# Down-projection weights of the experts on ScalarE's DMA queue

**Profile.** The page is one execution under the profiler, slowest core; times in us unless marked ns, Lnnn a source line. Parts: engine busy times, 40 slices in busy tenths (PEclk is TensorE's granted clock), DMA queues, the critical chain, the costliest instruction groups (busy, mean ns, idle before and its releaser), DMA issues. The chain is left out here.

```text
span 1701.0 us, 17487 instructions
## 1 busy us (share of the span) xinstructions
PE 1370.7 (81%) x7088; PEld 617.2 (36%) x7088; DVE 505.8 (30%) x1015; ACT 258.4 (15%) x620; POOL 321.2 (19%) x339
## 2 busy tenths in 40 slices
PE   3999887979778878878847988896988788888882
PEld 3544576453222222222213455444322222222220
DVE  1134326233122122122223465323322222122123
ACT  1121323121000000000002315312000000000000
POOL 2011621001140113111001256500101110110100
PEclk9999979959999999999978999896999999999996
DMA  9822989238999999999978130013999999999994
GB/s 341 310 99 100 329 285 396 42 142 356 418 420 418 419 410 418 415 416 413 411 275 276 76 113 13 14 20 144 408 419 420 420 418 418 418 416 413 416 399 154
DMA packets 127673, 519.09 MB, mean 305 GB/s; under 512 B 25988, under 2 KB 31012, under 8 KB 111068
## 3 DMA queue, kind: packets, MB, share of 16 engines
q1 hardware_dynamic: 107832, 491.51, 72.6%
q0 software_dynamic: 11424, 13.23, 2.3%
q10 hardware_dynamic: 8336, 13.22, 2.2%
HBM read 515.96 MB, written 22.89 MB: 317 GB/s over the span
## 5 line engine op out<-in xcount | busy, mean ns | idle before, releaser
L2345 PE MATMUL ps<-ring,e_xT 128*64 128x512 f32 x2048 | 524.9, 660 | 162.6 <-DMA ring<-in_moe_w_up 159.9
L2345 PEld LDWEIGHTS ps<-ring,e_xT 128*64 128x64 f32 x2048 | 163.8, 149 | 473.8 <-issue 469.9
L2360 PE MATMUL ps<-ring,e_hidT 128*64 128x512 f32 x1024 | 233.7, 598 | 0.9 <-ACT e_hidT L2489 0.9
L2533 DVE TENSOR_SCALAR e_sig<-e_sig 128x256 f32<-128x256 f32 x64 | 19.1, 299 | 672.9 <-ACT e_sig L2494 672.9
L2401 POOL DMA_INDIRECT expert_rows<-e_y,plan_table x64 | 64.9, 1015 | 793.5 <-DVE e_y L2524 792.9
L2489 ACT COPY e_hidT<-ps 128x256 f32<-128x256 f32 x64 | 23.9, 373 | 652.6 <-PE ps L2352 652.6
L1035 PE MATMUL ps<-ring,hT 128*128 128x512 f32 (+1 forms) x288 | 116.6, 566 | 3.4 <-ACT hT L271 1.9
L2535 DVE RECIPROCAL e_sig<-e_sig 128x256 f32<-128x256 f32 x64 | 112.2, 1753 | 2.2
L2360 PEld LDWEIGHTS ps<-ring,e_hidT 128*64 128x64 f32 x1024 | 68.0, 136 | 119.4 <-issue 110.8
L2131 PE MATMUL ps<-ring,mixT 128*128 128x512 f32 x192 | 86.3, 609 | 1.7 <-PEq L1547 0.9
L1035 PE MATMUL ps<-ring,odd_hT 128*128 128x512 f32 (+1 forms) x192 | 82.2, 589 | 4.7 <-DVE odd_hT L275 4.7
(11 more groups left out here) (340 smaller groups left out, 1187.0 us busy)
## 6 DMA issues: line engine op xcount, KB each, us to landing
ring<-in_moe_w_gate SPq DMA_DIRECT2D x64, 2048.0 KB, 17.1
ring<-in_moe_w_up SPq DMA_DIRECT2D x64, 2048.0 KB, 21.6
ring<-in_moe_w_down SPq DMA_DIRECT2D x64, 2048.0 KB, 23.5
ring<-in_ada_w SPq DMA_DIRECT2D x24, 2048.0 KB, 13.5
ring<-in_even_w_in SPq DMA_DIRECT2D x5, 2048.0 KB, 19.2
ring<-in_odd_w_in SPq DMA_DIRECT2D x3, 2048.0 KB, 21.0
ring<-in_even_w_out SPq DMA_DIRECT2D x2, 2048.0 KB, 18.4
ring<-in_odd_w_out SPq DMA_DIRECT2D x2, 2048.0 KB, 17.7
```

Source lines behind the costliest of these rows:

```text
L2345: ins = nc.tensor.matmul(T.ps[f * BLK:(f + 1) * BLK, bank, :].rearrange("p (s n) -> p s n", s=2), mine, weights[:, :, c, f * (FF // 2):(f ...
L2360: ins = nc.tensor.matmul(T.ps[n * BLK:(n + 1) * BLK, bank, :], mine, weights[:, j, n * HALF:(n + 1) * HALF], start=(j == 0), stop=(j == FC ...
```

**Timings so far.**

- median of three runs: 1697.53 us
- profiled execution, time: 1702.82 us
- profiled execution, span: 1701.0 us
- TensorE matmul busy: 1370.7 us (81%)
- ScalarE busy: 258.4 us (15%)
- VectorE busy: 505.8 us (30%)
- queue q1, begun by SyncE: 491.51 MB, 72.6% of 16 engines
- queue q10: 13.22 MB, 2.2% of 16 engines

**Reference program.**

```python
def moe_experts(xt, expert_id, weight, w_gate, w_up, w_down):
    # w_gate, w_up: (32, 1024, 512); w_down: (32, 512, 1024), one set for each of the two layers
    ...  # tokens sorted into blocks by expert: xbuf, block_e
    def run(args):
        xb, e = args
        return (jax.nn.silu(xb @ w_gate[e]) * (xb @ w_up[e])) @ w_down[e]

    ybuf = lax.map(run, (xbuf, block_e)).reshape(cap, Dm)
    ...  # weighted and added back to the tokens
```

**Modification.** The down units of experts 1 to 31 of each layer are begun by ScalarE, on its own DMA queue; each waits for the same counter and the same value as before. ScalarE begins the down unit of expert e+1 at the end of its turn e, after the copy of the transposed tokens. SyncE passes over the down units that it has not begun by the start of the stage and begins the rest in the old order.

```diff
@@ -2372,6 +2372,10 @@
         @block.sync
         def _(sp):
+            while T.next_unit < first + 3 * N_EXP:
+                if T.units[T.next_unit][3] < 2:
+                    T.load_unit(sp, T.next_unit)
+                T.next_unit += 1
             T.load_until(sp, first + 3 * N_EXP + 2)
 
             def extra(i):
@@ -2495,6 +2499,8 @@
                 if e < N_EXP - 1:
                     act.wait_ge(turned.sem, turned.at(e + 2))
                     nc.scalar.copy(xT[:, 1 - s, :], T.ps[:, 0, :]).then_inc(turned_out.sem, turned_out.adds(1))
+                if e < N_EXP - 1:
+                    T.load_unit(act, down_unit(e + 1))
             for s in range(2):
                 act.wait_ge(stored[s].sem, stored[s].at(16 * N_EXP // 2))
             act.sem_inc(o["turn"].sem, 1)
```

**After the run.** Slower: a run takes 0.76% more time than it did.

| | before | after |
|---|---|---|
| median of seven runs | 1700.83 us (1696.08 to 1704.86) | 1714.44 us (1710.68 to 1718.22) |
| ratio, 95% interval | 1 | 1.0076 [1.0057, 1.0096] |
| profiled execution, time and span | 1702.82, 1701.0 us | 1716.54, 1714.7 us |
| mean granted TensorE clock | 0.911 | 0.895 |

The account below looks back on a forecast made before the run. The prediction took the weight stream, with full DMA engines, to bound the expert stages. Twice 4 to 10 us per layer made 8 to 20 us, taken as 12: 1709.5 us, range 1697 to 1722.

Parts of the forecast that it names:

- SyncE gains nothing by not standing behind the down slot: SyncE's weight loads: slots come free in the order of the units, so no gate or up load starts earlier; gain none.
- ScalarE's wait and issue cost nothing: ScalarE's turn: it reaches the new wait idle and the slot is free before its next work is due; cost none.
- the down units come early and the up units late: Expert weight stream: down units share the engines at once and come early; gate and up units, which TensorE awaits, come later.
- side clause: Expert stages: if down units get a smaller share than half, their own lateness costs instead, about 4 us.
- the bytes stay, the stream stays full and the cost comes once per layer: Layer's last up unit: one to two down units moved ahead of it, 5 to 10 us; bytes and full stream unchanged.
- it costs 4 to 10 us per layer: Both expert stages: twice 4 to 10 us is 8 to 20 us slower, taken as 12.
- two queues might fill the engines better: Expert stream of some 970 us: 1.5% gives back 14.5 us, ending about 1695 us; faster by over 0.3% given 0.13.

**Why the prediction was right, and where its reasons were not.**

The main cause: on a queue of their own the down units no longer arrive in the order in which TensorE needs the weights. It then waits for a unit that it would have had, frees ring slots later, and the stream of loads, which sets the pace of the expert stages, runs short. The change took 1714.44 us against 1700.83 (ratio 1.0076 [1.0057, 1.0096]). In the profiled executions the whole difference arises between the start of each expert stage and the gate/up matmuls of its last expert. For the same bytes within 0.4 MB (0.9 us) the changed kernel needed 7.8 and 5.8 us more in the two layers. With all loads moved to ScalarE but kept on one queue in the old order, the kernel took 1702.62 us against 1700.72 (ratio 1.0006 [0.9989, 1.0022]). With down units of another packet size, two queues cost 14.1 us over one.

**That SyncE gains nothing by not standing behind the down slot: right.** Slots come free in the order of the units. Before and after, a gate load goes out as soon as the gate/up matmuls that used its slot are over; after the change SyncE still waits for the same moment, and the loads aren't earlier. The Trainium skill, in "DMA: Bandwidth & Descriptors", section "Issuing engines are not separate DMA queues", says that starting DMAs from several engines saves only the time that the sequencer takes to begin them. The trace agrees as far as it goes: a down load took SyncE 0.38 us to begin, and the next gate slot came free only 9.6 us after that load had gone out.

**That ScalarE's wait and issue cost nothing: right.** The kernel with every load on ScalarE shows it: three times the waits and issues, and TensorE waited 81.7 and 79.6 us for up units in the two layers, against 81.0 and 79.0 us before.

**That the down units come early and the up units late: wrong for this change.** The prediction took the two queues to share the engines about evenly, and kept the other case, a small share for the down units, in a side clause. The side clause is what happened. Down units landed 27.7 us after their issue instead of 23.5, up units 17.7 instead of 21.6; TensorE waited 169.2 us for down and 10.1 us for up. A packet of the down queue carries 4 KB and one of the gate/up queue mostly 16 KB, and the queues take turns packet by packet: between 690 and 700 us they moved 209 packets (0.85 MB) and 202 packets (3.00 MB). At 85 GB/s the 2.1 MB of a down unit need about 25 us, by estimate from these numbers. The Trainium skill, in "DMA: Bandwidth & Descriptors", section "Queues, rings and completion order", says that each DMA engine goes round the queue rows that have work, one packet at a time. Its packet is a bundle of several descriptors, while a packet of the profile is here one row; the equal counts agree with taking turns and don't tell how many rows make a turn. With down rows of 16 KB the down units landed after 14.7 us, and the waits went back to the up units (157.3 us). The prediction could have read this from the source, where a gate or up unit has 16 KB in one piece for a partition and a down unit rows of 4 KB.

**That the bytes stay, the stream stays full and the cost comes once per layer: the bytes were right, the full stream was wrong.** This is the step that failed. Long waits for a down unit (up to 12.2 us) leave TensorE with no slot to free. Around one of them the gap between two gate loads was 24.5 us, and in 20 us the stream moved 7.29 MB instead of 8.23. In 2 us slices over 400 us of each stage, the stream was under 380 GB/s in 22 and 30 of 200, against 6 and 5 before; outside these holes it was no slower. The bytes that had been moved out of order at the end, which the prediction made the price, come to 0.9 us of the 13.6.

Trials over a part of the experts show when a hole counts. With the second queue for the last four experts of each layer alone the kernel took 2.0 us more (ratio 1.0014 [1.0003, 1.0024]), so the end alone is a small part. With the last four alone given back it took 6.6 us more (1.0041 [1.0020, 1.0063]), so much had been built up before and wasn't made up in four experts. With the second queue for the first half only it took no more at all (0.9993 [0.9976, 1.0011]): sixteen experts in the old order make up everything. The lag is thus neither a fixed price at the end nor a price per expert. It builds up over many experts, and counts where the layer ends before it is worked off.

**That it costs 4 to 10 us per layer: right in size, in good part by luck.** The traces put 7.8 and 5.8 us on the two layers; the sum had 12 us for both. But it rested on a full stream, and the price that it put on the case that came about, late down units, was about 4 us per layer, without a working: too small, since it left out the holes. The form that it took to be the likely one, down units moved ahead of the last up unit, was seen in part with the down weights in 16 KB rows. There two queues cost 14.1 us over one, inside its 5 to 10 us per layer; in the second layer 1.95 MB were left to move behind the last up unit on one queue and 0.05 MB on two, but over both layers this order is worth some 7 us, and a slower stream is the rest.

**That two queues might fill the engines better: it didn't happen.** From 500 to 800 us the stream fell from 418, 415 and 415 GB/s to 412, 413 and 407.

What stays open: the kernels with a part of the experts on the second queue overlap in their intervals, and the one with the second half there (1.0038 [1.0015, 1.0062]) spread from 1701.24 to 1716.23 us in single runs. How a stream that is behind catches up, and why it was slower with 16 KB rows on two queues, is not shown. Why the waits for down units grow to 12 us at some experts and not at others was not tried.

The TensorE clock is not the cause by itself. Its granted mean fell from 0.911 to 0.895, but the expert matmuls (L2345 and L2360 together) were busy for 747.3 us after and 758.6 us before. It adds to single holes: after TensorE had stood idle for 12.19 us before a down product, the 16 matmuls took 5.89 us instead of 3.65 (the granted clock was 0.50, the lower of its two levels, for their first 3.6 us), and their slot came free 2.2 us later. What that is worth in all was not tried.

**What to carry to other kernels.**

Where a stream of loads fills the DMA engines, the one queue is what keeps it in the order of need: here a second queue added no bandwidth and took the order away, and the loads with the smaller packets came last. If the loads free their slots in that order, a late one also holds up those behind it, and the stream runs short. Before moving loads off an engine that "waits", look whether its next load could begin any earlier; here every slot came free in the same order anyway. And a lag in this stream cost only where the stage ended before it was made up, so a trial over a part of the stage can look free.

**What the runs showed of the hardware.**

- The width of a row in the source counts even at 4 KB: with 16 KB rows for the down units alone, on one queue, the kernel was 10.4 us faster (ratio 0.9930 [0.9908, 0.9953]), and the expert stream ran at 423 GB/s between 1230 and 1640 us. It ran at 417 in the kernel before. The results differ, and with them the inputs of the second layer; in the first layer, whose experts get the same inputs, the stage took 486.2 us instead of 490.7.
- Two hardware queues share the 16 DMA engines by packets and not by bytes: in 10 us 202 packets of one and 209 of the other (3.00 and 0.85 MB). With 16 KB packets on both it was 136 and 133 (1.98 and 2.03 MB, between 640 and 650 us). The same 2.1 MB landed after 27.7 us in 4 KB packets and after 14.7 us in 16 KB packets.
- A second queue doesn't slow the stream by itself: outside the slices under 380 GB/s it ran at 420 and 424 GB/s in the two layers, at 418 and 419 on one queue.
